# Another order for the first chunk, the table preparation, and the S5 and norm products of a two-layer decoder step

**Profiler page.** The page is one execution under the profiler, slowest core; times in us unless marked ns, Lnnn a source line. Parts: engine busy times, 40 slices in busy tenths (PEclk is TensorE's granted clock), DMA queues, the critical chain, the costliest instruction groups (busy, mean ns, idle before and its releaser), DMA issues.

```text
span 3303.0 us, 62718 instructions; the slowest of 8 cores (3300.1 to 3303.0 us)
## 1 busy us (share of the span) xinstructions
PE 3272.9 (99%) x21644; PEld 2079.5 (63%) x21644; DVE 1864.3 (56%) x4083; ACT 725.4 (22%) x1356; POOL 442.5 (13%) x523
## 2 busy tenths in 40 slices
PE   8999999999999999999999999999999999999998
PEld 6666666666666666666666666666666666666665
DVE  7777677766677666444454445444657444444445
ACT  3222313223222323111211112111221211131113
POOL 0001300002200022000200012000220200020000
PEclk9999999999999999999999999999999999999999
DMA  8754677664677643444344344444444443455443
GB/s 180 152 107 84 116 145 137 122 114 78 116 128 126 106 78 65 77 79 72 66 81 68 68 77 72 75 72 71 71 71 73 71 74 67 72 98 104 72 74 89
DMA packets 197024, 302.90 MB, mean 92 GB/s; under 512 B 97520, under 2 KB 134000, under 8 KB 196720
## 3 DMA queue, kind: packets, MB, share of 16 engines
q0 software_dynamic: 62640, 227.08, 42.6%
q1 hardware_dynamic: 132448, 69.58, 8.3%
q10 hardware_dynamic: 1632, 2.23, 0.3%
HBM read 497.92 MB, written 30.06 MB: 160 GB/s over the span
## 4 chain that ended last, share of the span: by engine, by line
PE 95%; DVE 2%; POOL 1%; DMA 1%; issue 1%; ACT 1%; SPq 0%; ACTq 0%; DVEq 0%; POOLq 0%
PE ps L798 63%; PE ps L884 27%; PE ps L1017 2%; DVE sb_xn L1391 1%; POOL sb_rstd L701 1%; DMA sb_x<-xT 1%; PE ps L972 0%; PE ps L854 0%; PE ps L968 0%; DMA sb_wlast<-wpc 0%; PE ps L950 0%; PE ps L787 0%; DVE sb_hid L1417 0%; ACT L1170 0%; DVE sb_x L1378 0%
## 5 line engine op out<-in xcount | busy, mean ns | idle before, releaser
L798 PE MATMUL ps<-sb_xn,sb_wbf 128*128 128x408 bf16 (+1 forms) x14208 | 2211.4, 317 | 0.5 <-DVE sb_ze L1667 0.5
L798 PEld LDWEIGHTS ps<-sb_xn,sb_wbf 128*128 128x128 bf16 x14208 | 1383.7, 98 | 791.2 <-issue 4.2
L1417 DVE TENSOR_TENSOR sb_hid<-ps,sb_tmp 128x408 bf16<-128x408 f32 (+1 forms) x768 | 409.5, 535 | 1142.5 <-PE ps L798 1011.8
L884 PE MATMUL ps<-sb_hid,sb_wbf 128*128 128x408 bf16 (+1 forms) x6048 | 941.5, 317 | 8.5 <-DVE sb_hid L1417 5.6
L1427 DVE SCALAR_TENSOR_TENSOR sb_x<-ps,sb_x 128x408 f32<-128x408 f32 (+1 forms) x1536 | 764.8, 531 | 136.6 <-PE ps L884 83.6
L1170 ACT ACTIVATE sb_tmp<-ps 128x408 f32<-128x408 f32 (+1 forms) x768 | 359.3, 472 | 2121.9 <-PE ps L798 2113.4
L884 PEld LDWEIGHTS ps<-sb_hid,sb_wbf 128*128 128x128 bf16 x6048 | 590.3, 98 | 349.2 <-issue 14.7
L683 POOL DMA_DIRECT2D sb_wbf<-wpc x430 | 230.4, 538 | 2748.2 <-PE ps L798 1897.1
L701 POOL TENSOR_TENSOR sb_rstd<-sb_rstd,sb_sq 128x1088 f32<-128x1088 f32 x72 | 179.9, 2498 | 50.7 <-ACT sb_sq L1098 44.1
L1391 DVE SCALAR_TENSOR_TENSOR sb_xn<-sb_x,sb_small,sb_rstd 128x408 bf16<-128x408 f32 (+1 forms) x264 | 143.6, 589 | 0.0
L1098 ACT ACTIVATE sb_sq<-sb_x 128x1088 f32<-128x1088 f32 x84 | 92.6, 1107 | 97.6 <-POOL sb_rstd L701 54.5
(11 more groups left out here) (179 smaller groups left out, 916.5 us busy)
## 6 DMA issues: line engine op xcount, KB each, us to landing
sb_wbf<-wpc POOLq DMA_DIRECT2D x430, 512.0 KB, 6.9
sb_cs<-w_cs SPq DMA_DIRECT2D x20, 408.0 KB, 6.4
sb_x<-xT SPq DMA_DIRECT2D x8, 544.0 KB, 14.3
w_xs<-sb_xn SPq DMA_DIRECT2D x16, 272.0 KB, 6.5
sb_U<-w_xs SPq DMA_DIRECT2D x128, 34.0 KB, 3.8
sb_xn<-w_ys SPq DMA_DIRECT2D x128, 34.0 KB, 6.0
yT<-sb_x SPq DMA_DIRECT2D x8, 544.0 KB, 9.0
sb_mc<-w_mc SPq DMA_DIRECT2D x20, 216.0 KB, 5.1
```

What stands on the lines that cost most here:

```text
L798: mm = T.matmul(self.bank(g)[:, 0:nsz], w[:, k, :], self.xn[:, h, k, n0:n0 + nsz], start=(k == 0), stop=(k == KT - 1))
L884: mm = T.matmul(self.bank(g)[:, 0:nsz], wv[kk // 2][:, kk % 2, m * 128:(m + 1) * 128], self.hid[:, kk, n0:n0 + nsz], start=(kk == 0), stop ...
L1417: V.tensor_tensor(self.hid[:, j, n0:n0 + nsz], self.bank(self.g[("up", f, c, h, j, n)])[:, 0:nsz], self.tmp[u % 4][:, 0:nsz], ALU.mult).th ...
```

**Timings so far.**

- time, median: 3304.79 us
- the profiled execution's own time: 3304.16 us
- its span, slowest core: 3303.0 us
- spans of the eight cores: 3300.1 to 3303.0 us
- TensorE busy: 3272.9 us, 99% of the span
- VectorE busy: 1864.3 us, 56%
- ScalarE busy: 725.4 us, 22%
- share of TensorE in the chain that ended last: 95%
- TensorE waited for hidden products of VectorE (L1417), down products: 5.6 us in 4 waits, longest 1.4
- TensorE waited for additions of VectorE (L1427), down products: 2.6 us in 1 wait, at 302 us

**Reference program.**

```python
for i in range(DEPTH):                       # DEPTH = 2
    x = x + 0.5 * _ffn_half(x, norm_g[i, 0], ffn_w_gate_up[i, 0], ffn_w_down[i, 0])
    h = _rmsnorm(x, norm_g[i, 1])
    if i % 2 == 0:
        m, r, im = _s5_mixer(h, s_re[j], s_im[j], ...)   # diagonal complex state space, then GLU
    else:
        m, b = _conv_mixer(h, buf[j], conv_w_in[j], conv_w[j], conv_w_out[j])
    x = x + m
    x = x + 0.5 * _ffn_half(x, norm_g[i, 2], ffn_w_gate_up[i, 1], ffn_w_down[i, 1])
y = _rmsnorm(x, final_norm_g)

def _ffn_half(x, g, w_gu, w_down):           # D_MODEL 1024, D_FF 4096
    h = _rmsnorm(x, g)
    gate, up = jnp.split(h @ w_gu, 2, axis=-1)
    return (jax.nn.silu(gate) * up) @ w_down
```

**Modification.** Five things change in order or place; what is computed stays.

- First chunk: TensorE sums the squares of pieces 0 and 1, runs units (0,0), (0,1) and (1,0), sums piece 2, and then runs the other units in an order that comes to piece 2 late. ScalarE and VectorE follow.
- The second weight piece waits for pieces 0 and 1 of x, no longer for piece 2.
- The angles go to later slots: the five groups of ScalarE's sines from slots 2, 5, 8, 11, 14 to 5, 8, 14, 21, 30, VectorE's angles from slots 0 to 10 to 4 to 29. The first sines (sn, cs) move from the start to slot 5.
- In the S5 output the middle pair (q = 1) runs its mc products first and kx last.
- Norm products on VectorE: 4 in each of 6 slots in place of 5 in each of 5, and 3 in each of 8 ahead of S5. The power step that belongs to the last slot of a chunk comes after 22 of the 24 additions, in place of 12, in chunks 5 and 6.

```diff
-ANGS = [2, 5, 8, 11, 14]
+ANGS = [5, 8, 14, 21, 30]
+ANGD = {4: 3, 6: 4, 9: 5, 13: 6, 17: 7, 20: 8, 25: 9, 29: 10}
+FIRST = (0, 0, 0)
+
+FIRSTSEQ = [(None, 0), (None, 1), (0, 0), (0, 1), (1, 0), (None, 2), (1, 1), (2, 0), (2, 1), (0, 2), (1, 2), (2, 2),
+            (3, 0), (3, 1), (3, 2)]
+FIRSTUNIT = [e for e in FIRSTSEQ if e[0] is not None]
...
-            if p == 0:
-                for i in range(2):
-                    G.wait_ge(self.ld_xa[i], 16)
-            if p == 1:
-                for i in range(2, 12):
-                    G.wait_ge(self.ld_xa[i], 16)
+            for i in (range(0, 2), range(2, 8), range(8, 12))[p] if p < 3 else ():
+                G.wait_ge(self.ld_xa[i], 16)
...
-        for n in range(3):
-            self.pe_start(n)
...
+    def pe_ffn_first(self):
+
+        f, c, h = FIRST
+        for j, n in FIRSTSEQ:
+            if j is None:
+                self.pe_start(n)
+                continue
+            P = self.piece[("gu", f, c, h, j)]
+            if n == 0:
+                self.wait_piece(P)
+            wv = self.wbf[P % NWBF][:, :].rearrange("p (h k c) -> p h k c", h=2, k=KT)
+            self.pe_acc(self.g[("gate", f, c, h, j, n)], wv[:, 0], h, n, j == 0)
+            self.pe_acc(self.g[("up", f, c, h, j, n)], wv[:, 1], h, n)
...
-            for m in range(2):
-                T.matmul(out[m], self.kx[i][:, 2 * q + m, :], self.U[:, 2 * (q0 + q) + m, :], start=True, stop=False)
+            late = q == 1
+            if not late:
+                self.pe_s5_k(out, q0, q, i, True)
             for a, n in enumerate(("re", "im")):
                 for m in range(2):
                     r = slice(64 * m, 64 * m + 64)
-                    mm = T.matmul(out[m], self.mc[i][r, q, a, 16:144], self.hb[n][r, q, 1:1 + NB], start=False,
-                                  stop=(a == 1), tile_position=(64 * m, 0))
-                    if q == nq - 1 and a == 1:
+                    mm = T.matmul(out[m], self.mc[i][r, q, a, 16:144], self.hb[n][r, q, 1:1 + NB], start=(late and a == 0),
+                                  stop=(a == 1 and not late), tile_position=(64 * m, 0))
+                    if q == nq - 1 and a == 1 and not late:
                         mm.then_inc(self.pe_bg, 1)
+            if late:
+                mm = self.pe_s5_k(out, q0, q, i, False)
...
-        for n in range(3):
+        for n in range(2):
             self.act_start(n)
-        A.wait_ge(self.d_c, 5)
-        A.activation(T["sn"][:], T["u"][:], AF.Sin).then_inc(self.a_c, 1)
-        A.activation(T["au"][:], T["u"][:], AF.Abs).then_inc(self.a_c, 1)
-        A.wait_ge(self.a_c, 5)
-        A.activation(T["cs"][:], T["au"][:], AF.Sin, bias=self.halfpi[:], scale=-1.0).then_inc(self.a_c, 1)
+            self.act_start_rstd(n)
...
+            if (f, c, h) == FIRST and i == 0:
+                self.act_start(2)
+            if (f, c, h) == FIRST and i == 2:
+                self.act_start_rstd(2)
...
-            if 6 <= s < 11:
-                self.dve_norm(arg[0], arg[1], range(5 * (s - 6), min(24, 5 * (s - 5))))
+            if 6 <= s < 12:
+                self.dve_norm(arg[0], arg[1], range(4 * (s - 6), 4 * (s - 5)))
...
-            if i == 12 and kind in ("s5", "prep"):
+            if i == (22 if (f, h) == (0, 0) and c in (5, 6) else 12) and kind in ("s5", "prep"):
                 self.dve_slot(kind, arg, s)
             self.dve_add(f, c, h, m, n)
...
-        if s < 12 and s % 3 < 2:
-            self.dve_angles(3 + s // 3 * 2 + s % 3)
-        elif 12 <= s < 16:
+        if 12 <= s < 16:
             self.dve_consts_rest(s - 12)
+        if s in ANGD:
+            self.dve_angles(ANGD[s])
...
-        if 6 <= s < 11:
-            self.dve_norm(1, h, range(5 * (s - 6), min(24, 5 * (s - 5))))
+        if 6 <= s < 14:
+            self.dve_norm(1, h, range(3 * (s - 6), 3 * (s - 5)))
```

More of the change, by code:

```diff
@@ L311, in ffn @@
                 piece(("gu", f, c, h, j), base + j)
-                for n in range(3):
[L313 to L316, removed]
+            for j, n in self.units(f, c, h):
+                if j is None:
+                    group(("norm", 0, 0, n), self.a_ln, n + 1)
+                    continue
+                u = self.tu[("hid", f, c, h, j, n)] = len(self.tu)
+                group(("gate", f, c, h, j, n), self.a_t, u + 1)
+                group(("up", f, c, h, j, n), self.d_t, u + 1)
+                if n == 2:
+                    ends(("gu", f, c, h, j))
             for i in range(2):
@@ L382, in conv @@
                 adds(5, h, m, self.piece[("zo", h, m // 2)] + 1)
-        for n in range(3):
-            group(("norm", 0, 0, n), self.a_ln, n + 1)
         for h in range(NH):
@@ L463, in bdone, with units @@
         return self.bg[name] + 1
+    @staticmethod
+    def units(f, c, h):
+        return FIRSTSEQ if (f, c, h) == FIRST else [(j, n) for j in range(4) for n in range(3)]
     @staticmethod
@@ L861, in pe_ffn @@
         T = self.nc.tensor
-        start = (f, c, h) == (0, 0, 0)
-        if c == 0 and not start:
+        start = (f, c, h) == FIRST
+        if start:
+            self.pe_ffn_first()
+        elif c == 0:
             self.wait_norm((0, 2, 3, 5)[f], h)
-        for j in range(4):
+        for j in range(0 if start else 4):
             P = self.piece[("gu", f, c, h, j)]
@@ L869, in pe_ffn @@
             for n in range(3):
-                self.pe_acc(self.g[("gate", f, c, h, j, n)], wv[:, 0], h, n, start and j == 0)
+                self.pe_acc(self.g[("gate", f, c, h, j, n)], wv[:, 0], h, n)
                 self.pe_acc(self.g[("up", f, c, h, j, n)], wv[:, 1], h, n)
@@ L971, in pe_s5_y, with pe_s5_k @@
                     r = slice(64 * m, 64 * m + 64)
-                    mm = T.matmul(out[m], self.mc[i][r, q, a, 16:144], self.hb[n][r, q, 1:1 + NB], start=False,
-                                  stop=(a == 1), tile_position=(64 * m, 0))
-                    if q == nq - 1 and a == 1:
+                    mm = T.matmul(out[m], self.mc[i][r, q, a, 16:144], self.hb[n][r, q, 1:1 + NB], start=(late and a == 0),
+                                  stop=(a == 1 and not late), tile_position=(64 * m, 0))
+                    if q == nq - 1 and a == 1 and not late:
                         mm.then_inc(self.pe_bg, 1)
+            if late:
+                mm = self.pe_s5_k(out, q0, q, i, False)
+                if q == nq - 1:
+                    mm[0].then_inc(self.pe_bg, 1)
+                    mm[1].then_inc(self.pe_bg, 1)
+    def pe_s5_k(self, out, q0, q, i, first):
+        T = self.nc.tensor
+        return [T.matmul(out[m], self.kx[i][:, 2 * q + m, :], self.U[:, 2 * (q0 + q) + m, :], start=first, stop=not first)
+                for m in range(2)]
     def pe_glu(self, h):
@@ L1077, in act_start, with act_start_rstd @@
                          self.x[:, 0, 2 * i:2 * i + 2, n0:n0 + nsz], AF.Square).then_inc(self.a_sqs, 1)
+    def act_start_rstd(self, n):
+        A = self.nc.scalar
+        n0, nsz = PC[n]
         A.wait_ge(self.pe_grp, self.done("norm", 0, 0, n))
@@ L1176, in act_ffn @@
         A = self.nc.scalar
[L1177 to L1180, removed]
+        for i, (j, n) in enumerate(FIRSTUNIT if (f, c, h) == FIRST else self.units(f, c, h)):
+            self.act_silu(f, c, h, j, n)
+            self.act_slot(*self.slot_of(f, c, h, i))
+            if (f, c, h) == FIRST and i == 0:
+                self.act_start(2)
+            if (f, c, h) == FIRST and i == 2:
+                self.act_start_rstd(2)
         if c == 7:
@@ L1194, in act_prep @@
         self.act_norm(0, 1, s - 82)
+        if s == ANGS[0]:
+            T = self.s5s
+            A.wait_ge(self.d_c, 5)
+            A.activation(T["sn"][:], T["u"][:], AF.Sin).then_inc(self.a_c, 1)
+            A.activation(T["au"][:], T["u"][:], AF.Abs).then_inc(self.a_c, 1)
+            A.wait_ge(self.a_c, 5)
+            A.activation(T["cs"][:], T["au"][:], AF.Sin, bias=self.halfpi[:], scale=-1.0).then_inc(self.a_c, 1)
         if s in ANGS:
@@ L1318, in dve @@
         self.dve_start(1)
-        self.dve_start(2)
         for h in range(NH):
@@ L1457, in dve_ffn @@
             return self.dve_ffn_last()
[L1458 to L1463, removed]
+        for i, (j, n) in enumerate(FIRSTUNIT if (f, c, h) == FIRST else self.units(f, c, h)):
+            self.dve_hid(f, c, h, j, n)
+            kind, arg, s = self.slot_of(f, c, h, i)
+            if not (kind in ("s5", "prep") and i == 11):
+                self.dve_slot(kind, arg, s)
+            if (f, c, h) == FIRST and i == 2:
+                self.dve_start(2)
         for i, (m, n) in enumerate(DOWN):
-            if i == 12 and kind in ("s5", "prep"):
+            if i == (22 if (f, h) == (0, 0) and c in (5, 6) else 12) and kind in ("s5", "prep"):
                 self.dve_slot(kind, arg, s)
```

**Forecast.** TensorE, busy for 99% of the span, was taken as the bound: 3304.8 us, less 14 us of gains, plus 25.5 us for the stall with backlog and restart, gives about 3316 us, range 3304 to 3323 us.

**Outcome.** New time over old: 1.004, so close to no change.

The changed kernel takes 3317.85 us against 3304.49 us for the kernel before in the same comparison: a ratio of 1.004, with an interval of 1.0027 to 1.0053. The profiled execution took 3317.45 us, its span is 3316.3 us on the slowest core, and the eight cores lie between 3311.7 and 3316.3 us. The medians given are over all executions, some of which were slow because a die ran at a lower clock; over the fast ones alone they are 3304.0 us before, 3317.4 us after, and 3303.2, 3307.2, 3294.0, 3294.3 and 3323.3 us in the experiments as they follow, and differences in the text are taken between these.

The account below looks back on a forecast made before the run.

Parts of the forecast that it names:

- The chain of the cc loads: Third chunk: stores, wait, x loads, then cc loads landing at 167 to 173 us; TensorE stands 22 us at the down products.
- The queue as a cause: SyncE's queue: cc loads wait behind eight large x loads; if not, stall under 14 us, or 3291 us with no stall.
- The restart: After the third chunk's stall: 3.5 us added for VectorE's backlog and a slow restart of TensorE.
- The start: First chunk: TensorE no longer idles 1.93 us ahead of the sums of piece 2; gain 2.7 us.
- S5 order: S5 output: one change to 64-row products and back, 0.19 us, less in each of 22 blocks; gain 4 us.
- the four norm waits: TensorE's four waits of 1.4 us behind the norm products go; gain 5.5 us.
- the additions: Most of TensorE's 2.6 us wait for additions goes; gain 2 us.

**Why the prediction was right.**

The forecast was 3316 us, within 3304 to 3323 us, and 3317.85 us were measured. Main cause of the slower time: TensorE stood for 20.4 us at the down products of the third chunk. VectorE stood for 25.8 us ahead of the first power step of round 1, whose coefficients (cc) came late, and the hidden products that TensorE wanted stand behind that step in VectorE's program. The two 64 KB loads of cc are issued by SyncE behind the last table stores, a wait for them, and eight loads of 544 KB. The change moved the last sines from slot 14 to slot 30 and left that queue as it was. With only SyncE's queue in another order (cc ahead, x loads behind the small stores of the next round) the kernel took 3294.04 us, 23.4 us less than the changed kernel, and TensorE had no wait from 120 to 450 us.

Point by point:

- The chain of the cc loads. The prediction took it from the kernel before: the wait for the stores, the issue of the x loads, and the time of the cc loads to land, and set it on a last sine near 140 us, for a landing at 167 to 173 us and a stall of 22 us. Measured: the last sine ended at 143.6 us, mostly because the second chunk had taken 4.4 us more and the third began that much later (the sines themselves waited 0.55 us for VectorE's angles); this moved the slot that needs cc as well; the stores landed faster, so that the x loads were issued 5.5 us later and not 8.2; the cc loads were there at 172.1 us; the stall was 20.4 us. With the cc loads put ahead of the x loads alone, the stall was 4.7 us: some 16 us of it are the eight large loads.
- The queue as a cause. In the kernel before, a cc load landed 18.5 us after its issue behind the x loads; in the changed one it took 15.9 us. The Trainium skill, "DMA: Bandwidth & Descriptors", section "Queues, rings and completion order", says that on each of the DMA engines descriptors of one queue are consumed in ring order. The trace agrees: VectorE went on 7 us after the end of the issue of the cc loads when they stood ahead of the x loads, and 16 us when they stood behind.
- The restart. The prediction took 3.5 us for VectorE's backlog and a slow restart. Measured: from the third chunk's down products to the fourth chunk's the delay grew from 21.9 to 24.4 us, so 2.5 us: 1.52 us for the first four down products in place of 0.85, a wait of 0.18 us, and 15.70 us for the other 92 in place of 14.22. The trace shows the granted clock:

```profile
172.00:175.00 3.00, 0.63 (x3) 0.29 (x4) 2.68 (x12) 0.00 (x0) 0.00 (x0) 0.50 0.87 157
175.00:178.00 3.00, 2.82 (x9) 1.02 (x8) 3.00 (x12) 0.00 (x0) 0.00 (x0) 0.50 0.21 61
178.00:181.00 3.00, 3.00 (x18) 1.83 (x17) 1.98 (x5) 0.00 (x0) 0.00 (x0) 0.81 0.00 0
```

  These are stretches of the changed kernel on its slowest core: the stretch and its length, then busy us (and instructions) of TensorE, its weight loads, VectorE, ScalarE and GpSimd, then the granted clock, the DMA share and GB/s. After the stall the clock is at 0.50 (1.2 GHz), and at 1.00 (2.4 GHz) again in the next 3 us. The Trainium skill, "TensorE: Matmul & The Clock Gate", Part 1, says that the throttled state is the default and that activity releases it; the rows agree.
- The second chunk was missed. The prediction added no loss there; the chunk took 4.4 us more (its start went from 3.0 us ahead of the kernel before to 1.4 us behind). Angles of 2.6 us on VectorE (100.39 to 102.95 us in its timeline) now share slots 17 and 20 with power steps of 1.2 to 1.4 us, so VectorE came late with the hidden products: waits of 1.02 and 1.41 us, and on the slowest core 1.7 us more in the down products behind them (15.90 us for 92 in place of 14.22). With the angles in their old slots those waits are not there and the chunk takes 44.2 us as in the kernel before, but the first chunk then starts its down products 2.7 us later (median of the cores), and the time is 3295.47 us: what late angles cost the second chunk, early ones cost the first.
- The start. 2.7 us were forecast, and between the two slowest cores 3.0 us remained in the first chunk. Part of that is luck: the slowest core of the kernel before had started later than its others, and between the medians of the eight cores the gain is 1.3 us. The rows show less idle time ahead of the third sum, 1.31 us for it in place of 2.43, and a wait of 0.67 us at the down products.
- S5 order. 4 us were forecast. A block of three takes 1.13 us and not 1.34, and with the old order put back alone the kernel took 3323.29 us, 5.9 us more, of which 4.7 us arose where S5 runs. The Trainium skill, "TensorEngine Tiling (Array Packing)", Key Properties, says that changing the tiling mode drains the TensorE. The trace agrees in so far as each change cost about 0.1 us here; it does not show what happens in that time.
- Norm products and additions. 5.5 us for the four norm waits and 2 us for the additions were forecast. The wait for additions went entirely: the delay falls from 24.4 to 21.7 us there, 2.7 us. The norm waits were mis-sized. All four of 1.4 us went, and where nothing took their place the delay fell by 1.8 us each. But at two of them a wait for additions of 1.06 us came, with 0.3 us for ScalarE in the chunk behind, and nothing was gained. The net is 2 x 1.8 us, 3.5 and not 5.5. One of the two places, in the changed kernel:

```profile
836.69 3.85 PE L907 MATMUL ps<-sb_hid,sb_wbf 128*128 128x408 bf16 x24
841.61 11.22 PE L907 MATMUL ps<-sb_hid,sb_wbf 128*128 128x408 bf16 x72 [1.06 <-DVE sb_x L1472]
...
860.49 1.71 PE L819 MATMUL ps<-sb_xn,sb_wbf 128*128 128x408 bf16 x9 [0.29 <-ACT sb_tmp L1206]
864.27 0.66 PE L794 MATMUL ps<-sb_ssum,sb_onesr 128*128 128x408 f32 x2 [0.86 <-POOL sb_ssum L710]
```

  And in the kernel before, where the row between these two is the one at 821.61 us with its wait of 1.39 us:

```profile
819.37 0.85 PE L884 MATMUL ps<-sb_hid,sb_wbf 128*128 128x408 bf16 x4
...
846.93 0.66 PE L787 MATMUL ps<-sb_ssum,sb_onesr 128*128 128x408 f32 x2 [0.75 <-POOL sb_ssum L701]
```

  From the first row to the last it is 27.58 us after and 27.56 us before. The last of the six slots now holds four norm products where it held none, and VectorE is late with the additions in place of the hidden product; no run took that slot's work away. From the seventh chunk to the end the delay falls from 21.7 to 13.2 us, 8.5 us; S5 order (4.6) and norm waits (3.5) are 8.1 us of that, and 0.4 us stay unexplained. The gains at the start, at the additions and at the norm products are read from the traces alone: no run put one of these parts back by itself.

The sum fits: -3.0 + 4.4 + 23.0 - 2.7 - 8.5 = +13.2 us, against 13.4 us in the medians. The forecast of +11 us came out close partly by luck, since the missed second chunk and the smaller norm gain (6.4 us together) were mostly offset by the stall with its restart (23.0 us against 25.5) and by gains somewhat above their estimates at the start, in S5 and in the additions.

**What to carry to other kernels.**

When work is moved later, follow what waits for it in an issue queue to the first consumer, and compare its slack before (here 26 us for the cc loads) with the shift; the engine that stands is not the one that was moved. A queue that is issued in order passes such a delay on to every small transfer behind the large ones: putting the first victim ahead alone brought 9.7 us back one chunk later through another engine. Work taken out of a crowded chunk pays only where the chunk that takes it has room.

**What the runs showed of the hardware.**

Two short waits, 1.02 and 1.41 us with four products between them, were followed by a lower granted clock on five of the eight cores of the changed kernel (0.57 to 0.81 from 108 to 112 us) and by no change on three (1.00) in the same execution. The cost of such waits is therefore not only their own length: on the slowest core the 92 products behind them took 1.7 us more, and with the x loads moved, the same two waits cost its slowest core nothing more (14.22 us for the 92). After a single wait of 1.39 us in the kernel before (at 821 us) the granted clock stayed at 1.00, and the 92 products took 14.43 us.
